# Splitting one weight block in quarters instead of four at the end of a weight-streaming encoder step

**Profiler page.** How to read it: one execution, slowest core, us unless ns; L and a number is a source line. 1 busy time by engine, 2 the same in 40 slices (tenths; PEclk the granted TensorE clock), 3 DMA queues, 4 the chain that set the end, 5 groups by cost and what they waited for, 6 DMA issues and landing times. The chain is left out here.

```text
span 913.6 us, 11499 instructions; the slowest of 8 cores (907.1 to 913.6 us)
## 1 busy us (share of the span) xinstructions
PE 874.0 (96%) x4665; PEld 727.3 (80%) x4665; DVE 678.3 (74%) x502; ACT 584.5 (64%) x515; POOL 27.5 (3%) x45
## 2 busy tenths in 40 slices
PE   8999999999999999999999999999999898899777
PEld 7999999999998777788888788888877776677555
DVE  5654554554556568798888798888789998999786
ACT  4644343443445676777777677777587786988674
POOL 1000000000000004000000000000000000000000
PEclk9999999999999999999999999999999999999999
DMA  8999975554553996999999999999999999999991
GB/s 255 334 330 337 298 245 190 191 190 146 189 185 139 257 311 218 303 330 339 333 334 333 337 334 335 338 335 335 336 336 334 334 339 320 337 339 338 328 314 59
DMA packets 39667, 262.99 MB, mean 288 GB/s; under 512 B 4688, under 2 KB 4960, under 8 KB 8992
## 3 DMA queue, kind: packets, MB, share of 16 engines
q1 hardware_dynamic: 38176, 257.40, 84.2%
q0 software_dynamic: 1440, 4.87, 2.0%
HBM read 260.55 MB, written 1.70 MB: 287 GB/s over the span
## 5 line engine op out<-in xcount | busy, mean ns | idle before, releaser
L726 DVE TENSOR_TENSOR wlo_sb<-raw_sb,whi_sb 128x2048 fp32r<-128x2048 f32 x239 | 544.2, 2294 | 176.4 <-ACT whi_sb L422 175.4
L422 ACT ACTIVATE whi_sb<-raw_sb 128x2048 fp32r<-128x2048 f32 x240 | 454.4, 1907 | 183.5 <-PE bank L1154 90.8
L1152 PE MATMUL bank<-whi_sb,xhi_sb 128*128 128x512 f32 x360 | 145.0, 403 | 2.0 <-DVE wlo_sb L726 1.0
L1153 PE MATMUL bank<-wlo_sb,xhi_sb 128*128 128x512 f32 x360 | 142.4, 395 | 0.0
L1154 PE MATMUL bank<-whi_sb,xlo_sb 128*128 128x512 f32 x360 | 142.1, 395 | 0.0
L1258 PE MATMUL bank<-xhi_sb,whi_sb 128*128 128x256 f32 x480 | 134.4, 280 | 1.7 <-DVE wlo_sb L726 1.7
L1259 PE MATMUL bank<-xlo_sb,whi_sb 128*128 128x256 f32 x480 | 134.0, 279 | 0.0
L1260 PE MATMUL bank<-xhi_sb,wlo_sb 128*128 128x256 f32 x480 | 134.0, 279 | 0.0
L1258 PEld LDWEIGHTS bank<-xhi_sb,whi_sb 128*128 128x128 f32 x480 | 90.1, 188 | 2.2 <-DVE wlo_sb L726 1.9
L1260 PEld LDWEIGHTS bank<-xhi_sb,wlo_sb 128*128 128x128 f32 x480 | 90.2, 188 | 0.0
L1259 PEld LDWEIGHTS bank<-xlo_sb,whi_sb 128*128 128x128 f32 x480 | 89.8, 187 | 0.3
(11 more groups left out here) (227 smaller groups left out, 954.8 us busy)
## 6 DMA issues: line engine op xcount, KB each, us to landing
raw_sb<-weights SPq DMA_DIRECT2D x239, 1024.0 KB, 22.0
raw_sb<-weights SPq DMA_DIRECT2D x20, 256.0 KB, 10.7
x_sb<-x SPq DMA_DIRECT2D x2, 512.0 KB, 5.7
z_sb<-norm_post POOLq DMA_DIRECT2D x2, 512.0 KB, 14.2
first_states_sb<-state POOLq DMA_DIRECT2D x1, 512.0 KB, 8.5
last_states_sb<-state POOLq DMA_DIRECT2D x1, 512.0 KB, 9.4
state_out<-first_states_sb POOLq DMA_DIRECT2D x1, 512.0 KB, 7.6
state_out<-last_states_sb POOLq DMA_DIRECT2D x1, 512.0 KB, 12.6
```

Of the source, the lines that this page charges most:

```text
L422: act.activation(whi[:, n % NHI, 0:width(n)], raw[slot_of[n]][:, 0:width(n)], ACT.Copy).then_inc(w_hi, 1)
L726: dve.tensor_tensor(wlo[slot_of[n]][:, 0:width(n)], raw[slot_of[n]][:, 0:width(n)], whi[:, n % NHI, 0:width(n)].bitcast(F32), ALU.subtract ...
L1152: pe.matmul(out, hi, w[0], start=start, stop=False)
L1153: pe.matmul(out, hi, w[1], start=False, stop=False)
```

**Timings so far.**

| | us |
|---|---|
| median of three runs | 914.03 (913.81 to 914.96) |
| the profiled execution's own time | 915.66 |
| its span, slowest core | 913.6 |
| spans of the eight cores | 907.1 to 913.6 |
| PE / DVE / ACT busy over the span | 874.0 / 678.3 / 584.5 |
| mean DMA rate over the span | 288 GB/s |

**Computes.**

```python
def swiglu_ffn(x, w_gate, w_up, w_down):
    return (jax.nn.silu(x @ w_gate) * (x @ w_up)) @ w_down

# end of each layer (D_MODEL 1024, D_FF 4096, all float32)
h = swiglu_ffn(rms_norm(x, norm_pre[i, 2]), ffn_w_gate[i, 1], ffn_w_up[i, 1], ffn_w_down[i, 1])
x = x + 0.5 * rms_norm(h, norm_post[i, 2])
```

**Modification.**

`PIECED` held block 0 and the last four blocks; now it holds block 0 and the last one. A, B and C are loaded by one DMA of 1 MB each instead of four of 256 KB, and copied and subtracted by one instruction each instead of four.

```diff
-    PIECED = (0,) + tuple(range(COUNT - 4, COUNT))
+    PIECED = (0, COUNT - 1)
     PIECES = 4
     PIECE = CHUNK // PIECES
```

**After the run.** About level: a run takes 0.28% more time than it did.

| | before | after |
|---|---|---|
| median, 16 runs each, us | 915.06 | 917.46 |
| ratio after/before, 95% interval | | 1.0028 (1.0016 to 1.0039) |
| profiled span, slowest core, us | 913.6 | 915.7 |
| spans of the cores, us | 907.1 to 913.6 | 907.3 to 915.7 |
| whole blocks copied (L422), quarters copied (L410) | 240, 20 | 243, 8 |

The change costs 0.28%, 2.6 us (1.5 to 3.6), where 0.3 us was forecast. Ratios leave out slow runs, in which cores of a die show a lower granted clock and take longer; in the last two experiments 12 of the 23 remaining runs of the kernel before, and 3 or 4 of each changed kernel's, still have two cores at about 0.965, and by the medians of the others (11 and 7 runs) the two ratios are 1.0054 and 1.0026 in place of 1.0024 and 1.0009. The page after, parts 1 and 2, hardly differs from that of before; such a loss has to be read from the timeline.

A forecast was written before the change was run, and what follows sets the result against it. The DMA bounds the stretch up to the block before A, TensorE the end. C's low part 0.2 us late plus about 0.1 us from the second coupling gives 0.3 us, so 914.3 us, range 913.2 to 915.7.

The forecast's parts named there:

- The stretch is fed by the DMA and TensorE has no gap near the end: Up to the block before A, ScalarE waits for the DMA until 887.87 us; TensorE has no gap from about 890.
- VectorE needs less time for whole blocks, which saves nothing on the end: VectorE on A and B together: 4.46 us instead of 4.90; no gain at the end, where TensorE is the limit.
- Blocks land 2.6 us apart, and C's low part is done 12.7 us after the copy of the block before A begins: After 887.87 us, A lands at 890.5, B at 893.1, C at 895.7; C's low part runs from 898.3 to 900.55.
- That is only 0.2 us after TensorE wants it: TensorE starts on C at 900.33 us; C's whole low part is done at 900.55, some 0.2 us late.
- A second coupling: C's quarters wait for the counts of D's: Counts for C's quarters 1 to 3 fall on D's first three quarters, adding about 0.1 us.
- The strongest way to a slower end: whole blocks landing 3.3 us apart: C lands at 897.8, low part done at 902.0, TensorE waits 1.6 us: 916.0 us; any slower result had chance 0.10.

The follow-up runs named there:

- the last two experiments: Against the kernel before: only C whole, A, B and D in quarters, 1.0024; the kernel after the change with C's quarters waiting for C's own low part alone, 1.0009.

**Why the prediction was wrong.**

The prediction was no measurable change (+0.3 us); measured was +0.28% (0.16 to 0.39), about 2.6 us. The last four weight blocks are called A, B, C and D here. The main cause: with C whole, TensorE can't begin on C until VectorE has subtracted the whole block (2.3 us), and VectorE comes to C only after B's whole low part and the hidden block; one quarter of C (0.6 us) was enough before. TensorE so waited 1.1 to 1.4 us for C on seven of eight cores. With A, B and C still loaded whole but copied and subtracted in quarters, the ratio was 0.9999 (0.9989 to 1.0008) and TensorE had no wait from the last turn on; with C alone back in quarters, in load and work, and A and B whole, it was 1.0002 (0.9990 to 1.0014). With C alone whole there was a loss again, 1.0024 (1.0006 to 1.0042), though partly by another path: there C's own load came late, so that its copy (1.9 us) stood in the series too, and the granted clock fell on three cores. Point by point:

- **The stretch is fed by the DMA and TensorE has no gap near the end.** Right for the kernel before: on all eight cores 12.3 us lie between the last turn and the final squares. After the change it is 12.3 to 14.7.
- **VectorE needs less time for whole blocks, which saves nothing on the end.** Right in direction (4.73 us for A and B against 4.90, where 4.46 was forecast) and in what it is worth.
- **Blocks land 2.6 us apart, and C's low part is done 12.7 us after the copy of the block before A begins (900.55 less 887.87).** Right: copies began 2.7, 2.4 and 2.5 us apart on the slowest core, and C's low part was done at 902.21, which is 12.68 after 889.53.
- **That is only 0.2 us after TensorE wants it.** This is the step that failed. It set the series of C against the moment at which TensorE came to C in one core of one trace, 12.46 us after the copy of the block before A began. That distance was taken as fixed, and it isn't: it hangs on how late the block before A lands against TensorE's progress. After the change TensorE stood ready after 11.6 us on that core (its last product began at 900.91 and they follow each other at 0.23 us) and waited 1.2 us for C, of which the profile counts 1.05 as idle. The trace of before already had it: on two other cores C's first quarter was copied only 10.1 and 10.2 us before the final squares, against 12.0 on the slowest core, 1.9 us later. On those cores, by estimate, a whole C, which needs 11.1 (1.9 + 2.3 + 6.9) from its copy on, would have been late by at least 1 us. The quarters covered what the landings varied by; the term for C, 0.2 us, measured 1.1 to 1.4 us on seven of eight cores. The waits for A and B had been put at nothing. In the mean of eight cores C's wait was 1.2 us, those for A and B 0.3 and the slower first product after a wait 0.1, 1.6 in all. Core 0 before the change, C's and D's quarters and the squares:

```profile
890.47 5.04 ACT L410 ACTIVATE whi_sb<-raw_sb 128x512 fp32r<-128x512 f32 x8
...
900.62 0.60 ACT L430 ACTIVATE gate_buf_sb<-bank 128x512 f32<-128x512 f32 x1 [4.13 <-PE bank L1154]
```

- **A second coupling: C's quarters wait for the counts of D's.** The reading of the counts was right, the cost of about 0.1 us was not there: with each quarter waiting for C's own count, 6.88 us lay between the first product with C and the squares, the same as with the coupling. Before the change it was 6.81; the difference is that the first product after a wait takes 0.47 us and not 0.39. The timed ratio of that kernel, 1.0009 (0.9988 to 1.0029), doesn't decide it.
- **The strongest way to a slower end: whole blocks landing 3.3 us apart.** The direction was right and the mechanism not; that its wait of 1.6 us is also the mean that was measured is luck. On the slowest core the copies of A, B and C came 2.4 to 2.7 us apart, and holding the whole loads back until about the times at which the quarters had been issued left a loss (1.0018, 1.0009 to 1.0027). With A, B and C loaded in quarters but still copied and subtracted whole the kernel lost as much as with the change (1.0023, 1.0014 to 1.0032).

The waits in the traces, which are no direct measure of kernel time, give 1.6 us of the 2.6. The remaining 1.0 us lies within the interval, which begins at 1.5; no run shows whether it is real. Why B lands later when the last blocks are loaded in quarters (its copy starts 6.9 us after that of the block before A, in the mean, against 5.5) was not tried. The times of issue may have to do with it, which is argued and not shown: after the change, on the slowest core, the last load had been issued by 880.09 us; with the quarters of before, the last issue began at 888.8.

```profile
851.76 17.01 SPq L397 DMA_DIRECT2D raw_sb<-weights  x5
868.81 11.28 SPq L395 DMA_DIRECT2D raw_sb<-weights  x4
```

**What to carry to other kernels.**

Near the end of a kernel, pieces are worth something not because they are faster (four took longer than the whole) but because the next engine can begin after the first one; count the series from the last landing to the consumer's first instruction, 4.4 us for one whole block here, and 7.7 where the block before it and another piece of work stood in the same series. Take the slack from all cores and from the spread of the landings, not from the slowest core of one trace: 0.2 us on that core stood against some 1 us on two others. And try the size of the loads and the size of the work apart: here the latter alone brought the loss.

**What the runs showed of the hardware.**

TensorE's clock fell after one of these waits. In the kernel with C alone whole, core 0 waited 2.30 us before C. The busy times and the granted clock around it:

```profile
888.00:892.00 4.00, 1.70 (x8) 1.07 (x8) 2.52 (x2) 4.00 (x7) 0.00 (x0) 1.00 0.03 11
892.00:896.00 4.00, 4.00 (x12) 3.11 (x13) 2.18 (x4) 0.49 (x2) 0.00 (x0) 0.60 0.00 0
896.00:900.00 4.00, 4.00 (x15) 2.65 (x14) 0.00 (x0) 0.00 (x0) 0.00 (x0) 0.97 0.00 0
```

The columns are the stretch, its length, busy time and count of PE, PEld, DVE, ACT and POOL, the granted clock, the DMA share and GB/s. The timeline of the same core:

```profile
891.91 0.47 PE L1152 MATMUL bank<-whi_sb,h_lo_sb 128*128 128x512 f32 x1 [2.30 <-DVE wlo_sb L726]
...
892.46 0.39 PE L1154 MATMUL bank<-whi_sb,h_lo_sb 128*128 128x512 f32 x1
892.69 0.51 PE L1152 MATMUL bank<-whi_sb,h_lo_sb 128*128 128x512 f32 x1
893.00 0.63 PE L1153 MATMUL bank<-wlo_sb,h_lo_sb 128*128 128x512 f32 x1
```

The first products after the wait still took 0.39 to 0.47 us, then they took 0.63, at the lower level of 1.2 GHz for most of the stretch from 892 to 896 us (granted clock 0.60 in the mean), and core 0 lost 1.6 us beyond its wait (8.44 us from C's start to the squares, against 6.88 without the drop). The same happened on cores 4 and 6 after gaps of 3.12 and 2.89 us; gaps of 0.34 to 1.86 us before C, on the other five cores, brought no drop. The length of the gap does not decide alone: with C and D in quarters, a gap of 2.37 us on core 4 (to 876.35 us) brought none, the granted clock being 1.00 from 876 to 884. That TensorE's clock is set by how busy it has been of late is also what the Trainium skill says (TensorE: Matmul & The Clock Gate, Part 1: The HAM clock gate). The drop after the longest gaps agrees with it; here it showed, and cost, after the work had begun again.

The last blocks land long after most of their bytes have moved. After the change, on the slowest core, all of the last load was issued by 880.09 us, yet B's copy waited for its load until 894.64 and C's until 897.12. Around these times the DMA engines had little left to move:

```profile
892.00:896.00 4.00, 4.00 (x27) 3.57 (x26) 3.61 (x2) 3.27 (x2) 0.00 (x0) 1.00 0.28 112
896.00:900.00 4.00, 4.00 (x19) 3.20 (x18) 3.79 (x6) 3.71 (x6) 0.00 (x0) 1.00 0.07 26
```

A mean share of 0.07 of 16 engines is about one engine's work, by estimate, and 26 GB/s. By the Trainium skill (DMA: Bandwidth & Descriptors, Why a DMA increments its semaphore by 16 and not by 1) a transfer is shared by up to 16 engines that finish independently, and only the full count says that all has landed; the late ends of these loads agree with that. Which engine was late, and why, no view here shows.
